# Last half of y in column halves, squares summed in parts, and three spread rows made on the chip: one step of a hybrid decoder on eight cores

## The chip, the cores and the metric

The program runs on the eight NeuronCores of one Trainium2 chip, one launch, the same instructions on each core with other data. Times are device microseconds of the slowest core, from one execution. A core has five engines with their own instruction queues (TensorE or PE, VectorE or DVE, ScalarE or ACT, GpSimd or POOL, SyncE or SP), which meet only through semaphores, and sixteen DMA engines that all its transfers share.

## What is computed

One layer of a decoder over 256 prompt positions and 8 new tokens in each of 8 sample sequences. All is float32. Each core makes the columns of 32 prompt positions and of one sample sequence (40 rows, `NT`), and reads every weight for it.

```python
xn = rmsnorm(x, norm_mix)
xl, gl, q, k, v, z, b_raw, a_raw, u_pool, g_lru, g_dn, g_pool = split_cols(xn @ w_in)
# o_lru: causal conv of xl, gated linear recurrence h, times gelu(gl)
# o_dn:  conv + silu of q, k, v; gated delta rule in chunks of 64; rmsnorm with dn_norm_w; times silu(z)
# o_pool: causal means over 2, 4, 8, 16 positions
merged = (sigmoid(g_lru) * (o_lru @ w_br_lru) + sigmoid(g_dn) * (o_dn @ w_br_dn)
          + sigmoid(g_pool) * (o_pool @ w_br_pool))
x = x + merged @ w_out
x = x + square(relu(rmsnorm(x, norm_mlp) @ w_up)) @ w_down
y = rmsnorm(x, norm_final)
```

The outputs are y and the new states of the three mixers.

## The kernel before

**The stream.** All weights are laid out ahead of time as 272 tiles `A["w"][i]` of 128 x 2048 (1 MB). SP issues them in the order in which TensorE uses them (`ORDER`); `PLAN` names each tile's ring slot, and ahead of an issue SP waits on `tile_used` for the tile that held the slot. There are 8 slots at first; ten more come free one by one, from the fifth tile after gate panel 9 on. A tile is a `group` ("p": half the rows of 256 columns, of k, v or the recurrence's input, used as stationary operand by `prefix_half` for all 264 positions) or a part of a panel ("t", "d": 256 rows by 1024 columns, moving operand of `panel_tile`, 40 rows out). In `panel_tile` the two column halves of 512 go to partitions 0 to 39 and 64 to 103, so a panel is a bank of 104 x 512.

**The order of work.** Each engine's program is written out by hand. TensorE's list at the end of its block says which small products (`kd_t`, `v_t`, `dn_step`, ...) stand between which tiles. `v_t(j)` transposes v of a group and waits for `v_ready`, which VectorE's `v_silu(j)` raises; `kd_t(j)` fills a bank which VectorE's `kd_cols(j)` empties. Behind `kd_cols(3)` VectorE finishes the gelu gate (`GL`), the gate of z (`ZS`, with the delta norm's gain `DNW`) and `v_silu(2)`. `MASK` zeroes the positions ahead of the prompt in `lru_scan`. MASK, DNW and the final gain FG are loaded by ScalarE's queue as full tiles whose rows repeat.

**The MLP.** For each of 8 panels of w_up (`panel(UP + j, ...)`): ScalarE takes relu, VectorE squares it, TensorE transposes it (`hidden_t`), then `down(j)` multiplies it with four tiles for each half d of the output, into banks 0 and 1 over all j.

**The end.** When a half is summed, VectorE adds it to x, squares, reduces to a column of `TF` and multiplies with FG. `fold(2)` adds the two partition groups of the sums on TensorE, `row_rms` makes the reciprocal root (with ScalarE's Sqrt), VectorE and ScalarE scale one half each, and SP and ScalarE store y.

Of the kernel before, what the change touches and what calls it, by code (L numbers as in the profile page):

```python
# [21 lines left out]
P = 128  # L22
# [124 lines left out]
def build(nc, A):  # L147
    with ExitStack() as ctx:
# [118 lines left out]
        gamma_psum, ego_ready = sem("gamma_psum"), sem("e_gamma_own")  # L267
        u_stored, prefix_loaded, pw_loaded = sem("u_stored"), sem("conv_states_loaded"), sem("pool_weights_loaded")
# [64 lines left out]
        def _(sp):  # L333
# [4 lines left out]
            for i in range(NTILES):  # L338
# [38 lines left out]
                sp.dma_start(ring[s][:], A["w"][i]).then_inc(ring_full[s], 16)  # L377
# [98 lines left out]
        def _(act):  # L476
# [18 lines left out]
            for dst, name in ((H0, "lru_h0"), (MASK, "seq_mask"), (BAND, "band"), (DNW, "dn_norm")):  # L495
                load(dst[:], A[name], st_loaded)
# [169 lines left out]
            act.dma_start(FG[:], A["fin_gain"]).then_inc(res_loaded, 16)  # L666
# [41 lines left out]
        def _(dve):  # L708
# [10 lines left out]
            def stt(out, a, s, b, op0, op1):  # L719
                return dve.scalar_tensor_tensor(out=out, in0=a, scalar=s, in1=b, op0=op0, op1=op1)  # L720
# [377 lines left out]
            dve.wait_ge(gth, 1)  # L1098
            link(stt(GL[:], GG[:], 1.0, GL[:], ALU.add, ALU.mult))
# [132 lines left out]
            def residual(p):  # L1232
                dve.wait_ge(tile_used, PANEL_END[OUT + p])
                if p == 0:
                    dve.wait_ge(res_loaded, 32)
# [11 lines left out]
            def row_squares(p):  # L1247
                x = X1[0:104, p * 512:(p + 1) * 512]
                link(tt(HM[0:104, :], x, x, ALU.mult))
                link(dve.tensor_reduce(TF[0:104, 10 + p:11 + p], HM[0:104, :], AX_X, ALU.add))  # L1250

            def row_rms(n, out, done, meanwhile=None):
                link(tt(TF[0:104, 10:11], TF[0:104, 10:11], TF[0:104, 11:12], ALU.add))
                dve.sem_inc(ss_ready, 1)
# [8 lines left out]
            row_squares(0)  # L1263
            residual(1)
            x1_t(1)
            row_squares(1)
            row_rms(8, R2, r2_ready)

# [9 lines left out]
            def gain(p):  # L1278
                x = X1[0:104, p * 512:(p + 1) * 512]
                link(tt(x, x, FG[0:104, p * 512:(p + 1) * 512], ALU.mult))  # L1280

            for p in range(2):
                dve.wait_ge(tile_used, DOWN_END[NPANEL - 1, p])
                x = X1[0:104, p * 512:(p + 1) * 512]
# [630 lines left out]
```

## Time and profile before

| | us |
|---|---|
| median of the runs shown | 916.8 |
| lowest and highest of the runs shown | 902.62, 919.92 |
| profiled execution | 900.28 |
| its span, slowest core (core 7) | 898.5 |
| spans of the eight cores | 893.8 to 898.5 |
| PE busy, DVE busy | 719.4, 261.6 |

The span goes from the first to the last instruction; 1.8 us of the profiled execution lie around it. The profile has 40 slices of the span with each engine's busy tenths, tables of what was issued and landed, and a timeline. Matmuls are pipelined and their ends are modelled; a PE that counts as busy is not at its peak. Since the engines' queues are in order, an instruction that waits holds up what is queued behind it, and the mark in square brackets at a row's end says how long the engine had been idle and what it was waiting for.

### The profile page before, as it was taken

How to read it: one execution, taken by the hardware profiler on the slowest of the kernel's cores; microseconds unless marked ns; L12 is line 12 of the kernel's file. 1: busy time of each engine (PE TensorE's matmuls, PEld its weight loads, DVE VectorE, ACT ScalarE, POOL GpSimd, SP SyncE). 2: the span in 40 equal slices, each digit the busy share in tenths (PEclk: the TensorE clock that was granted, in tenths of full speed). 3: DMA queues.
4: the chain of work that ended last, by engine and by line, in shares of the span. 5: the costliest groups of instructions: out<-in, count | busy, mean ns of one | idle time of the engine just before them, and what ended most of it. 6: DMA issues, size and time to landing. Idle time of an engine off the chain costs nothing.

```text
span 898.5 us, 8615 instructions; the slowest of 8 cores (893.8 to 898.5 us)
## 1 busy us (share of the span) xinstructions
PE 719.4 (80%) x3568; PEld 308.3 (34%) x3568; DVE 261.6 (29%) x590; ACT 94.2 (10%) x144; POOL 109.8 (12%) x172
## 2 busy tenths in 40 slices
PE   5999999998899999999979665666566666656664
PEld 4545555554465447655422111111111111111111
DVE  4777635698732331145431100000000000000003
ACT  3132121100000111022320000000000000000000
POOL 1404413404040000545000000000000000000000
PEclk9999999999899999999999999999999999999998
DMA  8999999999999999999999999999999999999993
GB/s 270 327 337 334 338 337 335 335 331 323 326 332 312 337 335 325 333 336 345 325 331 336 343 334 328 341 342 337 320 339 341 342 327 334 343 342 330 335 338 108
DMA packets 44667, 293.49 MB, mean 327 GB/s; under 512 B 7217, under 2 KB 8000, under 8 KB 9556
## 3 DMA queue, kind: packets, MB, share of 16 engines
q1 hardware_dynamic: 39861, 287.61, 95.6%
q10 hardware_dynamic: 4767, 5.33, 1.9%
q8 instruction: 28, 0.46, 0.2%
q14 instruction: 11, 0.09, 0.0%
HBM read 291.22 MB, written 1.70 MB: 326 GB/s over the span
## 4 chain that ended last, share of the span: by engine, by line
DMA 53%; PE 39%; DVE 6%; ACT 1%; issue 1%; SPq 0%; ACTq 0%; DVEq 0%
DMA b<-in_w 53%; PE main L1303 32%; PE aux L1303 6%; DVE b L713 3%; PE aux L1369 1%; DVE b L1022 1%; DVE b L720 1%; DVE b L727 0%; DVE b L716 0%; DVE b L1169 0%; ACT L628 0%; SPq L377 0%; DVE b L873 0%; ACT b L628 0%; ACT b L618 0%
## 5 line engine op out<-in xcount | busy, mean ns | idle before, releaser
L1303 PE MATMUL main<-b,b 128*40 128x512 f32 (+2 forms) x2752 | 652.8, 547 | 166.7 <-DMA b<-in_w 160.7
L1303 PEld LDWEIGHTS main<-b,b 128*40 128x40 f32 (+2 forms) x2752 | 254.5, 139 | 519.4 <-issue 255.4
L713 DVE TENSOR_TENSOR b<-b 104x512 f32<-104x512 f32 (+8 forms) x37 | 22.2, 599 | 327.6 <-ACT b L688 326.2
L713 DVE TENSOR_TENSOR b<-b,b 128x528 f32<-128x528 f32 (+31 forms) x134 | 73.4, 548 | 15.9 <-DMA b<-in_x 9.0
L1303 PE MATMUL aux<-b,b 32*32 32x32 f32 (+15 forms) x670 | 59.3, 282 | 6.4 <-DVEq L1043 3.5
L1303 PEld LDWEIGHTS aux<-b,b 128*128 128x128 f32 (+10 forms) x670 | 40.3, 137 | 40.8 <-issue 28.4
L447 POOL TENSOR_TENSOR b<-b,b 128x534 f32<-128x534 f32 x30 | 43.0, 1432 | 2.4
L444 POOL TENSOR_TENSOR b<-b,b 128x534 f32<-128x534 f32 x10 | 10.7, 1074 | 258.0 <-DVE b L713 229.6
L446 POOL TENSOR_TENSOR b<-b,b 128x534 f32<-128x534 f32 x30 | 33.7, 1122 | 2.4
L713 DVE TENSOR_TENSOR b<-main,b 128x512 f32<-128x512 f32 (+1 forms) x24 | 9.2, 428 | 71.0 <-PE main L1303 71.0
L720 DVE SCALAR_TENSOR_TENSOR b<-b,b 128x534 f32<-128x534 f32 (+9 forms) x39 | 21.1, 561 | 12.7 <-ACT b L628 4.4
L695 ACT ACTIVATE b<-aux 128x320 f32<-128x320 f32 x8 | 3.5, 438 | 197.6 <-PE aux L1369 197.6
L713 DVE TENSOR_TENSOR b<-b,main 104x512 f32<-104x512 f32 x4 | 2.8, 688 | 66.3 <-PE main L1303 66.3
L727 DVE RECIPROCAL b<-b 128x528 f32<-128x528 f32 (+4 forms) x9 | 18.3, 2032 | 11.5 <-ACT b L486 11.5
L688 ACT ACTIVATE b<-main,b 104x512 f32<-104x512 f32 x8 | 5.5, 689 | 132.1 <-PE main L1303 132.1
L720 DVE SCALAR_TENSOR_TENSOR b<-aux,b,b 128x128 f32<-128x128 f32 (+3 forms) x38 | 9.5, 310 | 30.5 <-PE aux L1303 30.4
L1369 PEld LDWEIGHTS aux<-b,b 104*128 104x128 f32 (+2 forms) x98 | 10.1, 142 | 18.9 <-issue 16.8
L486 ACT ACTIVATE b<-b 128x528 f32<-128x528 f32 (+4 forms) x9 | 4.1, 455 | 113.7 <-DVEq L725 113.7
L1369 PE MATMUL aux<-b,b 104*128 104x104 f32 (+2 forms) x98 | 14.8, 273 | 0.1
L618 ACT ACTIVATE b<-aux,b 128x267 f32<-128x267 f32 x16 | 7.7, 486 | 66.8 <-PE aux L1303 66.8
L515 ACT ACTIVATE b<-main,b 104x512 f32<-104x512 f32 (+1 forms) x11 | 7.4, 686 | 66.4 <-PE main L1303 66.4
L713 DVE TENSOR_TENSOR b<-aux,b 128x512 f32<-128x512 f32 (+5 forms) x12 | 6.8, 574 | 25.5 <-PE aux L1369 14.3
(122 smaller groups left out, 207.8 us busy)
## 6 DMA issues: line engine op xcount, KB each, us to landing
b<-in_w SPq DMA_DIRECT2D x272, 1024.0 KB, 29.6
b<-in_x SPq DMA_DIRECT2D x1, 1056.0 KB, 13.0
b<-in_pool_w ACTq DMA_DIRECT2D x1, 1024.0 KB, 12.0
b<-in_x SPq DMA_DIRECT2D x2, 264.0 KB, 6.4
b<-in_x SPq DMA_DIRECT2D x1, 528.0 KB, 10.8
b<-in_s_in ACTq DMA_DIRECT2D x1, 512.0 KB, 9.7
b<-in_gates ACTq DMA_DIRECT2D x2, 256.0 KB, 54.1
out_p_out<-b ACTq DMA_DIRECT2D x2, 256.0 KB, 11.8
```

The costliest lines, as they stand in the source:

```text
L444: ch.link(pool.tensor_tensor(out, x[:, :, 0:NC], k, ALU.mult))
L446: ch.link(pool.tensor_tensor(tmp, x[:, :, w:w + NC], k, ALU.mult))
L447: ins = pool.tensor_tensor(out, out, tmp, ALU.add)
L515: return act.activation(dst[0:rows, :], mb(2 + n % 2)[0:rows, :], func, scale=scale[0:rows, :])
L618: act.activation(dst, ax((3, 1)[i % 2], 0, NC), ACT.Tanh, scale=0.5, bias=bias).then_inc(gate_evac, 1)
L688: act.activation(HR[0:104, :], mb(2 + j % 2)[0:104, :], ACT.Relu, scale=R2[0:104, :]) \
L713: return dve.tensor_tensor(out, a, b, op)
L720: return dve.scalar_tensor_tensor(out=out, in0=a, scalar=s, in1=b, op0=op0, op1=op1)
L727: link(dve.reciprocal(y, y))
L1022: link(dve.stream_shuffle(rows, g3(D32[:], BL)[:, :, j + 1:BL], [j] * BL))
L1303: return pe.matmul(out, a, b, start=start, stop=stop)
L1369: return pe.transpose(out, src, ident[0:rows, 0:rows])
```

## The change

Three things change. The final gain, the mask and the delta norm's gain are loaded as single rows, and TensorE spreads them over the partitions as a product with ones (`mask_rows`, `final_gain`), from where VectorE copies them. The last half of the output (d = 1 of the last panel) is computed in two column halves of 2 x 256 by `last_tile`, in banks 2 and 3, and its last tile comes in two transfers. The squares are summed by the instruction that makes them, into one column of TF for each part, and `fold` adds the parts in PSUM.

```diff
@@ sync
-                sp.dma_start(ring[s][:], A["w"][i]).then_inc(ring_full[s], 16)
+                if i < NTILES - 1:
+                    sp.dma_start(ring[s][:], A["w"][i]).then_inc(ring_full[s], 16)
+            sp.dma_start(ring[s][:, 0:TILE // 2], A["w"][NTILES - 1][:, 0:TILE // 2]).then_inc(ring_full[s], 16)
+            sp.dma_start(ring[s][:, TILE // 2:], A["w"][NTILES - 1][:, TILE // 2:]).then_inc(last_half, 16)
@@ scalar
-            for dst, name in ((H0, "lru_h0"), (MASK, "seq_mask"), (BAND, "band"), (DNW, "dn_norm")):
-                load(dst[:], A[name], st_loaded)
+            load(H0[:], A["lru_h0"], st_loaded)
+            load(BAND[:], A["band"], st_loaded)
+            load(MASK[0:1, :], A["seq_mask"][0:1, :], st_loaded)
+            load(DNW[0:1, :], A["dn_norm"][0:1, :], st_loaded)
...
-            act.dma_start(FG[:], A["fin_gain"]).then_inc(res_loaded, 16)
+            for r in (0, 64):
+                act.dma_start(FG[r:r + 1, :], A["fin_gain"][r:r + 1, :]).then_inc(fg_loaded, 16)
@@ vector
             dve.wait_ge(gth, 1)
+            dve.wait_ge(rows_psum, 1)
+            dve.tensor_copy(MASK[:], ax(3, 0, NC))
+            dve.tensor_copy(DNW, ax(3, 512 - P, P)).then_inc(mask_ready, 1)
             link(stt(GL[:], GG[:], 1.0, GL[:], ALU.add, ALU.mult))
...
-            def row_squares(p):
-                x = X1[0:104, p * 512:(p + 1) * 512]
-                link(tt(HM[0:104, :], x, x, ALU.mult))
-                link(dve.tensor_reduce(TF[0:104, 10 + p:11 + p], HM[0:104, :], AX_X, ALU.add))
+            def row_squares(lo, hi, col):
+                x = X1[0:104, lo:hi]
+                stt(HM[0:104, 0:hi - lo], x, 1.0, x, ALU.mult, ALU.mult, TF[0:104, col:col + 1]).then_inc(ss_ready, 1)
...
             row_rms(8, R2, r2_ready)
+            for p in range(2):
+                dve.wait_ge(fg_psum, p + 1)
+                dve.tensor_copy(half_w(FG, p, 104), ax(2, r1=104)).then_inc(fg_ready, 1)
...
-            for p in range(2):
-                dve.wait_ge(tile_used, DOWN_END[NPANEL - 1, p])
-                x = X1[0:104, p * 512:(p + 1) * 512]
-                if p == 0:
-                    dve.wait_ge(ht_psum, NPANEL)
-                link(tt(x, x, mb(p)[0:104, :], ALU.add))
-                row_squares(p)
-                if p == 0:
-                    gain(0)
-            row_rms(9, R3, r3_ready, lambda: gain(1))
+            def add_down(lo, hi, ps, tiles, col):
+                dve.wait_ge(tile_used, tiles)
+                x = X1[0:104, lo:hi]
+                link(tt(x, x, ps[0:104, :], ALU.add))
+                row_squares(lo, hi, col)
...
+            x = half_w(X1, 1, 104)
+            link(tt(x, x, mb(1)[0:104, :], ALU.add))
+            add_down(0, 512, mb(0), DOWN_END[NPANEL - 1, 0], 13)
+            gain(0, 512)
+            add_down(512, 768, mb(2, 0, 256), NTILES - 2, 14)
+            gain(512, 768)
+            add_down(768, PANEL, mb(3, 0, 256), NTILES, 15)
+            row_rms(9, R3, r3_ready, lambda: gain(768, PANEL))
@@ tensor
+            def mask_rows():
+                pe.wait_ge(st_loaded, 16 * 5)
+                pe.wait_ge(xt_full, 1)
+                mm(ax(3, 0, NC), ones[0:1, :], MASK[0:1, :])
+                mm(ax(3, 512 - P, P), ones[0:1, :], DNW[0:1, :]).then_inc(rows_psum, 1)
...
-            prefix_half(7, 0, {1: lambda: kd_t(2, 7), 5: lambda: kd_t(3, 8)})
+            prefix_half(7, 0, {1: lambda: kd_t(2, 7), 5: lambda: kd_t(3, 8), 7: mask_rows})
...
+            def last_tile(t):
+                w = next_tile()
+                half, k0 = t // 2, t % 2 * 4
+                if k0 == 0:
+                    pe.wait_ge(t_evac[half], UP // 2 + NPANEL // 2)
+                for kb in range(4):
+                    if t == 3 and kb == 2:
+                        pe.wait_ge(last_half, 16)
+                    for c in range(2):
+                        ins = mm(mb(2 + half, 0, 256)[64 * c:64 * c + NT, :], of(HT[(NPANEL - 1) % 2])(k0 + kb),
+                                 w[:, kb * 512 + c * 256:kb * 512 + (c + 1) * 256], k0 + kb == 0, k0 + kb == 7)
+                ins.then_inc(tile_used, 1)
...
-            fold(2)
+            fold(5, 15, False, True)
```

TensorE's rows around the new products behind the first half of group 7, before and after. The names are those of the tiles that an instruction writes and reads, with a number of their own; b_64 is k, b_67 is v, b_153 the ones, b_150 the mask, b_130 the delta norm's gain. Before:

```order
L1369 MATMUL aux<-b_152,b_64 128x128 x4
L1303 MATMUL main<-b_57,b_49 128x264 x4
L1303 MATMUL main<-b_50,b_57 40x512 x4
L1369 MATMUL aux<-b_152,b_67 128x128 x4
L1303 MATMUL main<-b_51,b_57 40x512 x4
```

After:

```order
L1387 MATMUL aux<-b_152,b_64 128x128 x4
L1321 MATMUL main<-b_57,b_49 128x264 x4
L1321 MATMUL aux<-b_150,b_153 128x267
L1321 MATMUL aux<-b_130,b_153 128x128
L1321 MATMUL main<-b_50,b_57 40x512 x4
L1387 MATMUL aux<-b_152,b_67 128x128 x4
L1321 MATMUL main<-b_51,b_57 40x512 x4
```

The two products of one row stand one tile ahead of the transposes of v (`v_t(2)`, the row with b_67).

VectorE's rows at the same place; b_82 are the columns that `kd_cols` writes, b_67 is v. Before:

```order
L713 TENSOR_TENSOR b_82<-aux,b_159 128x512 x4
L720 SCALAR_TENSOR_TENSOR b_142<-b_128,b_142 128x320
L720 SCALAR_TENSOR_TENSOR b_141<-b_70,b_141 104x512
L720 SCALAR_TENSOR_TENSOR b_141<-b_141,b_130 104x512
L720 SCALAR_TENSOR_TENSOR b_67<-b_79,b_78 128x512
L720 SCALAR_TENSOR_TENSOR b_68<-b_79,b_78 128x16
```

After:

```order
L721 TENSOR_TENSOR b_82<-aux,b_159 128x512 x4
L1108 COPY b_150<-aux 128x267
L1109 COPY b_130<-aux 128x128
L728 SCALAR_TENSOR_TENSOR b_142<-b_128,b_142 128x320
L728 SCALAR_TENSOR_TENSOR b_141<-b_70,b_141 104x512
L728 SCALAR_TENSOR_TENSOR b_141<-b_141,b_130 104x512
L728 SCALAR_TENSOR_TENSOR b_67<-b_79,b_78 128x512
L728 SCALAR_TENSOR_TENSOR b_68<-b_79,b_78 128x16
```

The two copies, which wait for TensorE's new products, stand ahead of the gate of gl (b_142), of the gate of z (b_141) and of v.

VectorE's rows at the end, from the last half's addition to the root; b_58 is x, b_59 the gain, b_80 the squares, b_167 the columns of sums. Before:

```order
L713 TENSOR_TENSOR b_58<-b_58,main 104x512
L713 TENSOR_TENSOR b_80<-b_58 104x512
L1250 TENSOR_REDUCE b_167<-b_80 104x1
L713 TENSOR_TENSOR b_167<-b_167 104x1
L713 TENSOR_TENSOR b_58<-b_58,b_59 104x512
L716 TENSOR_SCALAR b_167<-aux 104x1
```

After, for the last two parts:

```order
L721 TENSOR_TENSOR b_58<-b_58,main 104x256
L728 SCALAR_TENSOR_TENSOR b_80,b_167<-b_58 104x256
L721 TENSOR_TENSOR b_58<-b_58,b_59 104x256
L721 TENSOR_TENSOR b_58<-b_58,main 104x256
L728 SCALAR_TENSOR_TENSOR b_80,b_167<-b_58 104x256
L721 TENSOR_TENSOR b_58<-b_58,b_59 104x256
L724 TENSOR_SCALAR b_167<-aux 104x1
```

The separate reduction and the addition of two sums are gone, and behind the last tile stand rows of half the width.

## Rows read from the trace of the kernel before

**Rows 1.** The page: busy tenths of the sixteen DMA engines in 40 slices.

```profile
DMA  8999999999999999999999999999999999999993
```

**Rows 2.** By stretch, core 7: PE, PEld, DVE, ACT, POOL busy, PEclk, DMA share, GB/s.

```profile
470.00:880.00 410.00, 268.80 (x1142) 62.67 (x1138) 12.32 (x25) 9.22 (x17) 0.00 (x0) 0.99 1.00 336
880.00:890.00 10.00, 7.67 (x32) 1.62 (x32) 2.34 (x4) 0.00 (x0) 0.00 (x0) 1.00 0.17 70
```

**Rows 3.** Timeline near 500 us; then DMA issues of 455 to 600 us.

```profile
504.75 1.92 PE L1303 MATMUL main<-b,b 128*40 128x512 f32 x8 [1.13 <-DMA b<-in_w]
...
b<-in_w SPq DMA_DIRECT2D x48, 1024.0 KB, 33.8
```

**Rows 4.** Timeline of the end, core 7: start, duration, engine, line, operation.

```profile
885.19 1.92 PE L1303 MATMUL main<-b,b 128*40 128x512 f32 x8 [0.57 <-DMA b<-in_w]
...
887.64 1.92 PE L1303 MATMUL main<-b,b 128*40 128x512 f32 x8 [0.53 <-DMA b<-in_w]
...
889.68 0.69 DVE L713 TENSOR_TENSOR b<-b,main 104x512 f32<-104x512 f32 x1 [7.59 <-PE main L1303]
890.41 0.69 DVE L713 TENSOR_TENSOR b<-b 104x512 f32<-104x512 f32 x1
...
891.85 0.16 DVE L713 TENSOR_TENSOR b<-b 104x1 f32<-104x1 f32 x1
...
892.13 0.51 PE L1303 MATMUL aux<-b,b 104*104 104x1 f32 x2 [2.57 <-DVEq L1254]
892.16 0.69 DVE L713 TENSOR_TENSOR b<-b,b 104x512 f32<-104x512 f32 x1
892.89 0.16 DVE L716 TENSOR_SCALAR b<-aux 104x1 f32<-104x1 f32 x1
...
895.09 0.34 ACTq L704 DMA_DIRECT2D out_y<-b  x1
```

**Rows 5.** DMA issues of the whole span: count, KB each, us to landing.

```profile
b<-in_fin_gain ACTq DMA_DIRECT2D x1, 512.0 KB, 15.2
...
b<-in_seq_mask ACTq DMA_DIRECT2D x1, 133.5 KB, 14.7
b<-in_params ACTq DMA_DIRECT2D x1, 101.0 KB, 3.2
...
b<-in_dn_norm ACTq DMA_DIRECT2D x1, 64.0 KB, 19.7
```

**Rows 6.** VectorE's groups by form: busy us, mean ns of one.

```profile
L720 DVE SCALAR_TENSOR_TENSOR b<-b,b 128x512 f32<-128x512 f32 x8 | 5.5, 690 | 3.0 <-ACT b L502 2.9
...
L1001 DVE COPY b<-aux 104x256 f32<-104x256 f32 x1 | 0.4, 425 | 1.7 <-PE aux L1303 1.7
```

**Rows 7.** VectorE's timeline: kd_cols(3), and the five instructions behind it.

```profile
269.85 0.69 DVE L713 TENSOR_TENSOR b<-aux,b 128x512 f32<-128x512 f32 x1 [3.31 <-PE aux L1369]
270.46 2.75 DVE L720 SCALAR_TENSOR_TENSOR b<-b,b 128x320 f32<-128x320 f32 x5
```

**Rows 8.** TensorE's timeline at the same place.

```profile
263.43 1.95 PE L1303 MATMUL main<-b,b 128*128 128x264 f32 x8
...
269.65 3.79 PE L1303 MATMUL main<-b,b 128*128 128x264 f32 x16
273.37 0.66 PE L1369 MATMUL aux<-b,b 128*128 128x128 f32 x4
```

**Rows 9.** Stretch 270 to 275 us on cores 7, 5 and 0, in this order.

```profile
270.00:275.00 5.00, 5.00 (x26) 2.24 (x26) 3.79 (x7) 0.00 (x0) 0.00 (x0) 1.00 0.82 242
270.00:275.00 5.00, 5.00 (x26) 2.84 (x25) 3.25 (x6) 0.00 (x0) 0.00 (x0) 1.00 0.62 234
270.00:275.00 5.00, 5.00 (x38) 1.48 (x36) 0.44 (x2) 0.00 (x0) 0.00 (x0) 1.00 1.00 378
```

**Rows 10.** TensorE's longest wait before 300 us; the granted clock of its stretch.

```profile
230.73 1.92 PE L1303 MATMUL aux<-b,b 32*32 32x32 f32 x64 [3.54 <-DVEq L1043]
...
225.00:250.00 25.00, 21.46 (x247) 12.38 (x243) 17.82 (x76) 0.00 (x0) 0.00 (x0) 0.86 1.00 326
```

More of the change, by code:

```diff
@@ L717, in ts, with stt @@
                     dve.tensor_scalar(out, a, s1, None, op0)
-            def stt(out, a, s, b, op0, op1):
-                return dve.scalar_tensor_tensor(out=out, in0=a, scalar=s, in1=b, op0=op0, op1=op1)
+            def stt(out, a, s, b, op0, op1, total=None):
+                return dve.scalar_tensor_tensor(out=out, in0=a, scalar=s, in1=b, op0=op0, op1=op1, accum_out=total)
             def rsqrt(n, src, v, y, t, out, mean, gain=None):
@@ L1664, in x1_t, with fold, fold_x1, final_gain @@
                 panel_t(2 + p, X1[:, p * 512:(p + 1) * 512], NT).then_inc(x1t_psum, 1)
-            def fold(n):
+            def fold(n, col, first, last):
                 pe.wait_ge(ss_ready, n)
+                ins = mm(ax(3, 504, 1, 0, 104), FOLD[0:104, 0:104], TF[0:104, col:col + 1], first, last)
+                if last:
+                    ins.then_inc(fold_psum, 1)
+            def fold_x1():
                 pe.wait_ge(x1t_ready, 2)
-                mm(ax(3, 504, 1, 0, 104), FOLD[0:104, 0:104], TF[0:104, 10:11]).then_inc(fold_psum, 1)
+                fold(1, 10, True, False)
+                fold(2, 11, False, True)
+            def mask_rows():
[3 more added lines that the diff above has]
+                mm(ax(3, 512 - P, P), ones[0:1, :], DNW[0:1, :]).then_inc(rows_psum, 1)
+            def final_gain(p):
+                if p == 0:
+                    pe.wait_ge(fg_loaded, 32)
+                    pe.wait_ge(x1t_ready, 1)
+                else:
+                    pe.wait_ge(fg_ready, 1)
+                for r in (0, 64):
+                    ins = mm(ax(2, 0, 512, r, r + NT), ones[r:r + 1, 0:NT], FG[r:r + 1, p * 512:(p + 1) * 512])
+                ins.then_inc(fg_psum, 1)
             pe.wait_ge(ident_ready, 1)
@@ L1752, in down @@
                     for t in range(4):
-                        panel_tile(d, lambda k: of(HT[j % 2])(k - 8 * j), 8 * j + 2 * t, NT, FF // P, 8 * j + 2 * t)
+                        if j == NPANEL - 1 and d == 1:
+                            last_tile(t)
+                            if t == 1:
+                                fold(3, 13, True, False)
+                            if t == 2:
+                                fold(4, 14, False, False)
+                            continue
+                        panel_tile(d, lambda k: of(HT[j % 2])(k - 8 * j), 8 * j + 2 * t, NT, FF // P - 8 * d, 8 * j + 2 * t)
                         if j == NPANEL - 2 and d == 0 and t == 1:
@@ L1757, in _ @@
             pe.wait_ge(x1t_ready, 1)
-            panel(UP, of(X1T), NT, KD, {1: lambda: x1_t(1), 3: lambda: pe.wait_ge(x1t_ready, 2), 5: lambda: fold(1)})
+            panel(UP, of(X1T), NT, KD, {1: lambda: x1_t(1), 3: lambda: pe.wait_ge(x1t_ready, 2), 5: lambda: (fold_x1(), final_gain(0)), 7: lambda: final_gain(1)})
             for j in range(1, NPANEL):
@@ L1784, in tile_stream @@
             group((K0, V0, XL0)[i // 4] + i % 4 * 256, t)
+        elif kind == "d" and i == (NPANEL - 1, 1):
+            x = w_down[i[0] * PANEL + 512 * (t % 2):i[0] * PANEL + 512 * (t % 2 + 1), PANEL:2 * PANEL].reshape(4, P, 2, 2, 256)
+            tiles.append(x[:, :, :, t // 2].transpose(1, 0, 2, 3).reshape(P, TILE))
         elif kind == "d":
```

19 lines of the change are left out of this document (11 added, 8 removed).

## Prediction

> **What bounds the kernel now.** I read the page first: the line of the sixteen DMA engines stands at 9 in nearly every slice [rows 1]. Then a table by stretches: from 470 to 880 us the DMA share is 1.00 at 336 GB/s while PE is busy 268.80 of 410 us; between 880 and 890 the share falls to 0.17 and PE still works [rows 2]. So the time is the weight stream, plus what is left after its last bytes. Two more things are to be seen. After about 500 us PE waits for a tile before each group of products, here 1.13 us, and a tile is issued 33.8 us before it lands, so at 3.1 us a tile (1.05 MB at 336 GB/s) some ten of them are queued [rows 3]; an engine that is late by a few us there delays no transfer. The timeline of the end shows the rest: the last two tiles start 2.45 us apart, eight matmuls take 1.92 us, and from VectorE's first addition at 889.68 to the first step of the reciprocal root at 892.89 it is 3.21 us; then come the root, the final scaling and the store of y, issued at 895.09 [rows 4], which the change leaves as they are. The profiled execution is 900.28 us, 898.5 of them its span; the sum is made against it. It lies 16.5 us under the median of the runs shown, 916.8, and 2.3 under their lowest.
>
> **Bytes.** The loads of fin_gain, seq_mask and dn_norm move 512.0, 133.5 and 64.0 KB [rows 5]. After the change four single rows of 9.5 KB together take their place. 700 KB, 0.717 MB, less at 336 GB/s [rows 2] is 2.13 us. They share the sixteen engines with the weights, which never rest, so each byte left out brings the next tile forward. Fin_gain's part, 0.516 MB or 1.54 us, falls where PE is about to wait for tiles to the end; the other 0.6 us falls in the first 40 us, far ahead of the stretch around 270 us spoken of below. I take all of it, **-2.13**; the bound is -1.5.
>
> **The last tile.** The last half of the output now comes in column halves, and the last tile in two transfers. At 2.45 us a tile [rows 4] its first half lands 1.2 us before the second, and that half's products need half of 1.92, 0.96 us, so they are done. Behind the last bytes stand the other half: **-0.9**, bounded by 0 and -0.96. That the second transfer costs nothing of its own rests on the queue: whole tiles, each a transfer with a completion of its own, follow at 2.45 us with no gap that a fixed charge would leave. A transfer alone does show one: params, 101 KB, took 3.2 us to land [rows 5], of which its bytes explain 0.2 at that pace. The bound is therefore 0 to 3 us; I take 0, as the row of queued tiles is the nearer. The Trainium skill, "DMA: Bandwidth & Descriptors", section "Anatomy of one DMA — SWDGE (gpsimd) path", speaks against the split: it gives each transfer a fixed cost of about 2.0 us, mostly completion. It measured another path of issue; if it were paid behind the last bytes the sum would come to 898.2.
>
> **The sums of squares.** Before, VectorE adds 512 columns, squares them, reduces, adds the two partial sums, and TensorE folds the groups; while it folds, VectorE multiplies 512 columns by the gain, and this ends last (892.16 to 892.89 [rows 4]). After, the last part has 256 columns: an addition, one instruction that squares and sums, then the fold of one column into a sum begun earlier, with a gain of 256 columns beside it. A 104x256 pass takes 425 ns [rows 6], the gap between linked steps is 0.04. From the end of the last sum the fold starts 0.12 later and lasts 0.51 [rows 4], and 0.04 is left to the next step, 0.67 in all; the gain of 256, 0.15 + 0.43 + 0.04 = 0.62, now hides behind it, and would be due next. So 0.43 + 0.04 + 0.43 + 0.67 = 1.57 in place of 3.21: **-1.64**. No row shows the sum output of that instruction. A scalar_tensor_tensor with two f32 inputs from SBUF runs 128x512 in 690 ns [rows 6], the same as the plain passes; to bound the output from above I double the 256 columns, +0.27, and add one 104x1 step, +0.16: -1.2. I stay at the row. The Trainium skill, "Vector Engine (DVE) Microarchitecture Reference", section "7. Points that are easy to get wrong", says that this instruction with two sources from SBUF that are not bf16 runs at half rate. Without the sum output the 690 ns disagree; if it held with it, the sum would be 0.27 more. The parts for columns 0 to 768, their two folds on PE and their gains lie behind earlier tiles, where PE waits 0.5 us and more for each; VectorE has 5 us for each and needs under 2.
>
> **Rows spread by TensorE.** Two products of a single row (267 and 128 columns) go to PE behind the first half of group 7, and two copies to VectorE behind the last kd_cols. Four products of 264 columns took 1.95 us, 0.49 each, so PE pays 0.49 + 0.24 = 0.73. Worse is the order. VectorE ended kd_cols(3) at 270.54 and ran the next five instructions without a pause to 273.21, the last of them the silu of v; PE took up v_t(2) at 273.37 with 0.16 us to spare [rows 7, 8]. After the change VectorE waits at rows_psum until PE has finished its last four products of the group, 1.95 us from 269.65, and the two new ones: 271.6 + 0.73 + 0.12 = 272.4. Two copies (0.43 and 0.3, by 425 ns for 256 columns [rows 6]) end near 273.15; queued behind them are the five instructions of 2.75 us, so v is ready at 275.9. PE arrives at v_t(2) at 274.1 and waits 1.8 us. PE is later by 0.73 + 1.8 = **2.5 us** from there on.
>
> Does this reach the end? PE works without pause here, so the delay frees ring slots later. In 270 to 275 us the stream itself had run low: its share is 0.82 on core 7, 0.62 on core 5, 1.00 on core 0 [rows 9]. On a core where the queue is empty the 2.5 us are paid in full; where a tile of about 3 us is still outstanding, none. From the bounds 0 and 2.5 I take **+0.6** for the slowest core, nearer to core 7's row; it ended last and lost 0.18 of 5 us. Later the same delay meets ten queued tiles [rows 3] and is gone by 500 us.
>
> **At no cost.** Spreading the final gain (two products of 512 columns twice, in pairs, about 0.9 us each time) and its two copies fall into the first panel of w_up; the cover is the wait of 1.1 us a tile and the queued tiles [rows 3]. Without it they would cost 2 us. A second issue of about 0.4 us on ScalarE's queue stands in the recurrence near 443 us, ahead of the same cover. VectorE's second copy puts square(0) back by 2 us; PE wants its result only two tiles later.
>
> **Sum.** -2.13 - 0.9 - 1.64 + 0.6 = -4.1: 900.28 becomes **896.2 us**. Its own range is 895.5 (nothing paid at 270 us) to 900.1 (1.5 + 0 + 1.2 gained, 2.5 paid), widened by 2.3 on each side, the distance of the lowest run shown from the profiled one: 893 to 902.4.
>
> **Rivals.** (1) The second transfer pays a completion of its own behind the last bytes, by the params row up to 2.9: 899.1. Against it stand the queued tiles; for it, that no half tile is in the trace. (2) The bytes bring nothing, because the stream is paced by TensorE's slots after 270 us: 898.3. For it speaks the share of 0.62 on core 5; against it the 1.00 at 336 GB/s from 470 us on [rows 2]. (3) Slower: the new wait of PE on VectorE at 274 us brings the clock down. When PE waited 3.54 us for VectorE at 227, the stretch 225 to 250 had a granted clock of 0.86 [rows 10], so part of it at the lower of the two levels, 1.2 GHz, and 0.14 x 25 = 3.5 us of work were lost. Together with 2.5 that is 6.0 us of delay where the queue is nearly empty; with no cover the time is 900.28 - 4.7 + 6.0 = 901.6. It turns slower once more than 4.7 us of delay reach the stream. Against it: waits of 1.1 us for tiles leave the clock at 0.99 from 470 to 880 us [rows 2, 3], and 1.8 lies nearer to these than to 3.54; the queue would also give some cover. The Trainium skill, "TensorE: Matmul & The Clock Gate", section "HAM oscillation — how this bites in real kernels", describes waits that return the array to half rate in this manner; the row at 227 us agrees.
>
> **Chances.** The forecast 0.65, rival (1) 0.08, (2) 0.09, (3) 0.08; 0.10 for what I haven't seen. All of them lie within 2%, about what a measurement of this kernel can tell from no change. Two of the three runs shown stand at 916.8 and 919.92, so a time taken like the median shown would be 916.8 - 4.1 = 912.7 with the same sum; the range reaches to it: 893 to 913. Faster by over 2%: 0.03; within: 0.94; slower by over 2%: 0.03.
>
> **What would show it.** The three loads gone and about 0.7 MB less read; the last group of matmuls near 1 us behind its wait for the second transfer; 1.5 to 2 us from VectorE's last addition to the root; PE idle for about 1.8 us ahead of v_t(2), with the wait put down to VectorE, and a DMA share near 270 to 285 that is lower than before on the odd cores. I'm wrong if the last landing comes later against the last tile but one than 2.45 us, if the summing instruction takes 0.7, or if the stream's gap at 270 us grows by more than 2.5.

## Result: half a per cent faster, and the profile after

The change takes 901.68 us (median of 23 runs, 895.62 to 964.84), the kernel before 905.71 on the same chip (23 runs, 899.39 to 931.86). The ratio is 0.9946, 95% interval 0.993 to 0.9961: 4.9 us faster, between 3.5 and 6.3. Runs in which some of the cores were disturbed are left out of every ratio, so it isn't the quotient of the medians, and where too few runs are left no ratio is given. The forecast was 4.1 us less than before; 4.1 lies in that interval, and the time in the range. The 896.2 us of the forecast starts from the single execution of 900.28 and belongs beside the profiled execution, not beside the median. The profiled execution takes 898.16 us, its span is 895.4, against 900.28 and 898.5 before.

The page's line of the DMA engines and of what was read, kernel after:

```profile
DMA  9999999999999999999999999999999999999994
...
HBM read 290.50 MB, written 1.70 MB: 326 GB/s over the span
```

The slices read as before [rows 1]; 0.72 MB less is read (291.22 MB before), as the forecast's 0.717. The DMA issues that answer to [rows 5] show where it went:

```profile
b<-in_fin_gain ACTq DMA_DIRECT2D x2, 4.0 KB
...
b<-in_seq_mask ACTq DMA_DIRECT2D x1, 1.0 KB
b<-in_dn_norm ACTq DMA_DIRECT2D x1, 0.5 KB
```

The stretches of core 7, columns as in [rows 2]:

```profile
470.00:880.00 410.00, 271.30 (x1177) 64.34 (x1175) 13.03 (x27) 9.63 (x18) 0.00 (x0) 1.00 1.00 337
880.00:890.00 10.00, 7.84 (x66) 3.96 (x62) 3.44 (x12) 0.00 (x0) 0.00 (x0) 1.00 0.21 85
```

The bound is the same: the engines have no rest from 470 us on, at 337 GB/s. The end of the timeline, core 7:

```profile
881.78 1.93 PE L1321 MATMUL main<-b,b 128*40 128x256 f32 x16 [0.54 <-DMA b<-in_w]
...
884.18 1.93 PE L1321 MATMUL main<-b,b 128*40 128x256 f32 x16 [0.20 <-DMA b<-in_w]
...
886.04 0.34 PE L1321 MATMUL aux<-b,b 104*104 104x1 f32 x2
...
886.32 1.93 PE L1321 MATMUL main<-b,b 128*40 128x256 f32 x16
888.36 0.42 DVE L721 TENSOR_TENSOR b<-b,main 104x256 f32<-104x256 f32 x1 [3.31 <-PE main L1321]
888.82 0.42 DVE L728 SCALAR_TENSOR_TENSOR b<-b 104x256 f32<-104x256 f32 x1
889.17 0.08 DVE L728 DVE_READ_ACCUMULATOR b<-b 104x1 f32 x1
889.17 0.42 DVE L721 TENSOR_TENSOR b<-b,b 104x256 f32<-104x256 f32 x1
...
889.30 0.34 PE L1321 MATMUL aux<-b,b 104*104 104x1 f32 x2 [1.06 <-DVE b L728]
889.76 0.16 DVE L724 TENSOR_SCALAR b<-aux 104x1 f32<-104x1 f32 x1 [0.17 <-PE aux L1321]
...
891.96 0.34 ACTq L712 DMA_DIRECT2D out_y<-b  x1
```

Two things answer to [rows 4]. From the first addition (888.36) to the first step of the root (889.76) it is 1.40 us in place of 3.21. And the last tile's sixteen products, at 886.32, wait for nothing and run 1.93 us in one piece: the second transfer had landed when they began or as they ran. So they don't end half a tile behind the last bytes.

Over the eight cores the end can be split into two parts, with the end of the last weight packet taken from the trace's single packets (means of eight cores, us; the last four kernels are those of the experiments):

| kernel | last weight packet | from it to the end of the products | from there to the first store of y |
|---|---|---|---|
| before | 884.21 | 2.28 | 5.29 |
| after | 883.52 | 1.89 | 3.48 |
| new end, loads as before | 885.16 | 1.93 | 3.48 |
| new loads, end as before | 883.82 | 2.30 | 5.29 |
| last tile in one transfer | 883.01 | 2.29 | 3.48 |
| change with full loads | 886.36 | 1.87 | 3.48 |

The means in the last two columns repeat within some 0.05 us; the first one comes from one execution each, and the mean of the cores' spans differs by 0.6 us (one standard deviation, the change) to 1.0 us (the kernel before) from one execution of a kernel to the next. The end gained 0.39 + 1.81 = 2.2 us. The rest of the 4.9 is the stream's: 2.7, between 1.3 and 4.1.

At 270 us (core 7) the new wait stands where [rows 7, 8] had none:

```profile
270.48 1.95 PE L1321 MATMUL main<-b,b 128*128 128x264 f32 x8
...
272.35 0.93 PE L1321 MATMUL aux<-b,b 1*128 1x267 f32 x4
...
273.21 1.92 PE L1321 MATMUL main<-b,b 128*40 128x512 f32 x8
...
273.39 0.44 DVE L1108 COPY b<-aux 128x267 f32<-128x267 f32 x1 [2.02 <-PE aux L1321]
...
273.74 0.28 DVE L1109 COPY b<-aux 128x128 f32<-128x128 f32 x1
273.94 2.75 DVE L728 SCALAR_TENSOR_TENSOR b<-b,b 128x320 f32<-128x320 f32 x5
...
276.74 0.66 PE L1387 MATMUL aux<-b,b 128*128 128x128 f32 x4 [1.61 <-DVE b L728]
```

VectorE waits 2.02 us for the row products, its five instructions follow the two copies, and PE waits 1.61 us for v. Core 7 between 265 and 285 us, first before, then after:

```profile
265.00:285.00 20.00, 20.00 (x109) 10.22 (x108) 5.06 (x9) 0.69 (x1) 0.00 (x0) 1.00 0.96 308
```

```profile
265.00:285.00 20.00, 18.39 (x104) 9.86 (x104) 5.84 (x12) 0.00 (x0) 0.00 (x0) 1.00 0.89 290
```

PE loses 1.61 of 20 us at an unchanged clock of 1.00, and core 7's stream rests 1.4 us more. Over the eight cores the share goes from 0.961 to 0.931, 0.6 us, in one execution of each.

### The profile page after: what moved, and what is told of

Read it like the earlier page. It is cut to its first block, busy times and chain, and to the rows that moved or that the text cites. A ratio compares the mean times of both kernels' runs of the same rounds, so it can differ in the third digit from the quotient of the medians.

```text
span 895.4 us, 8728 instructions; the slowest of 8 cores (890.5 to 895.4 us)
## 1 busy us (share of the span) xinstructions
PE 720.8 (81%) x3618; PEld 312.7 (35%) x3618; DVE 261.3 (29%) x597; ACT 94.2 (11%) x144; POOL 110.5 (12%) x172
## 4 chain that ended last, share of the span: by engine, by line
DMA 48%; PE 41%; DVE 9%; ACT 1%; issue 1%; SPq 0%; ACTq 0%; DVEq 0%
DMA b<-in_w 48%; PE main L1321 35%; PE aux L1321 6%; DVE b L721 4%; DVE b L1030 2%; DVE b L728 1%; PE aux L1387 1%; DVE b L735 0%; DVE b L724 0%; DVE b L1180 0%; DVE b L881 0%; ACT L635 0%; DVE b L1020 0%; ACT b L635 0%; ACT b L625 0%
## 5 line engine op out<-in xcount | busy, mean ns | idle before, releaser
L1321 PE MATMUL main<-b,b 128*40 128x512 f32 (+3 forms) x2784 | 651.3, 541 | 159.2 <-DMA b<-in_w 153.2
L1321 PEld LDWEIGHTS main<-b,b 128*40 128x40 f32 (+2 forms) x2784 | 257.8, 139 | 507.2 <-issue 254.8
L721 DVE TENSOR_TENSOR b<-b 104x512 f32<-104x512 f32 (+8 forms) x31 | 19.1, 616 | 322.7 <-ACT b L696 321.4
L1321 PE MATMUL aux<-b,b 32*32 32x32 f32 (+16 forms) x688 | 62.7, 285 | 7.8 <-DVEq L1051 6.5
L1321 PEld LDWEIGHTS aux<-b,b 32*32 32x32 f32 (+11 forms) x688 | 41.6, 137 | 43.9 <-issue 29.6
L721 DVE TENSOR_TENSOR b<-b,main 104x512 f32<-104x512 f32 (+1 forms) x6 | 3.6, 599 | 65.9 <-PE main L1321 65.9
L1030 DVE STREAM_SHUFFLE b<-b 128x496 f32<-128x496 f32 (+30 forms) x31 | 13.6, 438 | 0.0
```

Of the source, the lines that this page charges most:

```text
L721: return dve.tensor_tensor(out, a, b, op)
L1030: link(dve.stream_shuffle(rows, g3(D32[:], BL)[:, :, j + 1:BL], [j] * BL))
L1321: return pe.matmul(out, a, b, start=start, stop=stop)
```

## Experiments

The theory behind them is the prediction's: four terms, each at its place. The rivals are that the bytes bring nothing, that a transfer pays its own completion, and that the wait costs the clock. After the result one question came to these: why the split gave 0.4 us and not 0.9. Either the second transfer has a price, or PE's own steps, and not the landing, set the last tile. Where an expectation uses letters for theories, they stand for the accounts whose numbers it gives beside them.

### The new wait taken away

The row products go behind `kd_t(2)`, ahead of the first half's products, and the copies behind `kd_cols(2)`, where VectorE has time.

```diff
                 kd_cols(j, 5 + j)
+                if j == 2:
+                    dve.wait_ge(rows_psum, 1)
+                    dve.tensor_copy(MASK[:], ax(3, 0, NC))
+                    dve.tensor_copy(DNW, ax(3, 512 - P, P)).then_inc(mask_ready, 1)
 
             dve.wait_ge(gth, 1)
-            dve.wait_ge(rows_psum, 1)
-            dve.tensor_copy(MASK[:], ax(3, 0, NC))
-            dve.tensor_copy(DNW, ax(3, 512 - P, P)).then_inc(mask_ready, 1)
...
-            prefix_half(7, 0, {1: lambda: kd_t(2, 7), 5: lambda: kd_t(3, 8), 7: mask_rows})
+            prefix_half(7, 0, {1: lambda: (kd_t(2, 7), mask_rows()), 5: lambda: kd_t(3, 8)})
```

> The change, with the two row products moved on TensorE to behind kd_t(2) and the two copies on VectorE to behind kd_cols(2), where VectorE was idle for 3.3 us. Theory A (the wait is paid): TensorE's wait of 1.6 us ahead of v_t(2) is gone, 0.9 us of products stay, the DMA share between 270 and 285 us rises, and the time falls by 0.6 us (0 to 1.6) against the change: ratio to before near 0.994. Rival B (the queued tiles cover the wait): the wait goes, the stream and the time stay as in the change, 0.9946 within its interval.

Measured: ratio to the kernel before 0.9938 [0.9912, 0.9963]. The trace has the products at their new place, and PE finds v ready:

```profile
263.22 0.93 PE L1322 MATMUL aux<-b,b 1*128 1x267 f32 x4
...
264.19 0.43 DVE L1107 COPY b<-aux 128x267 f32<-128x267 f32 x1 [0.17 <-PE aux L1322]
...
271.90 0.66 PE L1388 MATMUL aux<-b,b 128*128 128x128 f32 x4
```

The wait of 1.61 us is gone, and the mean DMA share of 265 to 285 us is 0.9625, about that of before (0.961). It would seem that the 0.6 us are given back, but the share itself scatters. Four more kernels below have this wait, 1.61 us on each core at a clock of 1.00: their shares are 0.9625 (loads alone), 0.9525 (two tiles split), 0.946 (last tile in one transfer) and 0.9375 (full loads). The new end alone doesn't have it, and stands at 0.949. The means, 0.946 of five with the wait and 0.958 of three without, lie 0.2 us apart, which is within the scatter. So the runs don't show what the wait costs the stream, if anything; the two intervals overlap, so the times can't show it either.

### The wait made longer

The row products go one tile later, directly ahead of `v_t(2)`.

```diff
-            prefix_half(7, 0, {1: lambda: kd_t(2, 7), 5: lambda: kd_t(3, 8), 7: mask_rows})
-            in_part(7, 2, 8, {2: lambda: v_t(2, 9), 4: lambda: kds_t(10)})
+            prefix_half(7, 0, {1: lambda: kd_t(2, 7), 5: lambda: kd_t(3, 8)})
+            in_part(7, 2, 8, {2: lambda: (mask_rows(), v_t(2, 9)), 4: lambda: kds_t(10)})
```

> The change, with the two row products one tile later on TensorE, right ahead of v_t(2), so VectorE gets them 1.9 us later and TensorE's wait there grows from 1.6 to about 3.5 us. Theory A (the wait is paid as far as the queued tiles don't cover it, about one tile of 3 us): the DMA engines idle 1 to 2 us more between 270 and 290 us and the time is 1 to 2 us above the change, ratio 0.9965; if the wait also brings the clock down, as rival 3 of the prediction has it, TensorE loses up to 3.5 us more, the ratio comes near 1.0 and the stretch shows a granted clock under 1. Rival B (covered): as the change, 0.9946.

Measured: ratio 0.9992 [0.9968, 1.0015], so all of the gain is gone. PE's timeline of core 7, then cores 4 and 7 between 275 and 280 us (the clock is the third number from the end):

```profile
268.09 0.60 PE L1387 MATMUL aux<-b,b 128*128 128x128 f32 x4
...
276.64 1.11 PE L1387 MATMUL aux<-b,b 128*128 128x128 f32 x4 [3.46 <-DVE b L728]
277.68 4.74 PE L1321 MATMUL main<-b,b 128*40 128x512 f32 x16
```

```profile
275.00:280.00 5.00, 5.00 (x14) 1.09 (x12) 0.56 (x1) 0.00 (x0) 0.00 (x0) 0.51 0.54 174
...
275.00:280.00 5.00, 3.36 (x10) 1.32 (x12) 2.21 (x5) 0.00 (x0) 0.00 (x0) 0.66 0.71 279
```

After a wait of 3.46 us core 4 works the whole stretch at 0.51, the lower of the two levels (1.2 GHz), and the eight cores lie between 0.50 and 0.84. On core 7 the four transposes take 1.11 us in place of 0.66, the next sixteen products 4.74 in place of 3.63. Against the change that is 1.85 of wait and 1.56 of slower work more: 2.54 + 3.41 = 5.95 us of delay. Over the eight cores the slower work of these two groups is between 1.4 and 3.0 us. The sum is near the 6.0 that rival (3) had set down, but by other parts: the rival had 2.5 of delay at a wait of 1.8, and 3.5 of slower work. The mean DMA share of 265 to 285 us falls to 0.819, 2.2 us below the change's. By the ratios it is 0.0046 x 905.7 = 4.2 us slower than the change, with an uncertainty of 2.5.

### The new end alone

The change with the three loads in full and without the row products and their copies.

```diff
-            load(MASK[0:1, :], A["seq_mask"][0:1, :], st_loaded)
-            load(DNW[0:1, :], A["dn_norm"][0:1, :], st_loaded)
+            for dst, name in ((H0, "lru_h0"), (MASK, "seq_mask"), (BAND, "band"), (DNW, "dn_norm")):
+                load(dst[:], A[name], st_loaded)
...
-            for r in (0, 64):
-                act.dma_start(FG[r:r + 1, :], A["fin_gain"][r:r + 1, :]).then_inc(fg_loaded, 16)
+            act.dma_start(FG[:], A["fin_gain"]).then_inc(res_loaded, 16)
...
-            dve.wait_ge(rows_psum, 1)
...
```

> Only the end is changed: column halves, last tile in two transfers, squares summed in parts; gain, mask and delta norm are loaded in full as before and no rows are spread. Theory A, by the trace of the change: from the last bytes of the stream to the issue of y 5.6 us in place of 7.8, so 2.2 us less than before, ratio 0.9976, with the read bytes and TensorE's time at 270 us unchanged. Rival B, by the prediction: 2.5 us less, 0.9972. Rival C: the end gives less, because a shorter end meets the engine that lands last at another moment: 1 us or less, 0.999.

Measured: ratio 0.9965 [0.9945, 0.9986], 3.2 us faster (1.3 to 5.0), which leaves out rival C's 1 us or less and doesn't tell the other two accounts apart. The table above gives 2.28 + 5.29 - 1.93 - 3.48 = 2.2 us of it at the end: the end's share of the change doesn't depend on the loads.

### The loads alone

The kernel before with rows, row products and copies of the change; squares, column halves and the split stay as before. Parts of the difference to the change:

```diff
-                stt(HM[0:104, 0:hi - lo], x, 1.0, x, ALU.mult, ALU.mult, TF[0:104, col:col + 1]).then_inc(ss_ready, 1)
...
+                link(tt(HM[0:104, :], x, x, ALU.mult))
+                link(dve.tensor_reduce(TF[0:104, 10 + p:11 + p], HM[0:104, :], AX_X, ALU.add))
...
+                link(tt(TF[0:104, 10:11], TF[0:104, 10:11], TF[0:104, 11:12], ALU.add))
...
-            sp.dma_start(ring[s][:, TILE // 2:], A["w"][NTILES - 1][:, TILE // 2:]).then_inc(last_half, 16)
+                sp.dma_start(ring[s][:], A["w"][i]).then_inc(ring_full[s], 16)
```

> Only the loads are changed: single rows of gain, mask and delta norm, spread by TensorE at the change's places; the end is as before. Theory A, by the prediction: 2.1 us of bytes less, 0.6 paid for the wait: 1.5 us less than before, ratio 0.9983, and the last bytes of the stream 1.5 us earlier on the mean of the cores. Rival B: the wait of 2.5 us is paid in full and eats the bytes: 0.999 to 1.001. Rival C: the timing of the change, 4.9 us less than before, less the 2.2 us of the end leaves 2.7 us: 0.997.

Measured: no ratio, as two of the six runs are left, 898.93 and 900.13 us. Twelve of the kernel before on the same chip have a mean of 903.5 and a standard deviation of 1.6, so the loads alone are 4.0 us faster, give or take 2.6. That leaves out rival B, whose best was 0.9 us; it can't tell A's 1.5 from C's 2.7. The execution of 898.93 has the end of before, 2.30 + 5.29 us, and its last packet at 883.82; of that time one execution says little, being uncertain by 0.6 to 1.0.

### The change with full loads

Only the bytes come back; the row products, the copies and the wait stay.

```diff
-            load(MASK[0:1, :], A["seq_mask"][0:1, :], st_loaded)
-            load(DNW[0:1, :], A["dn_norm"][0:1, :], st_loaded)
+            for dst, name in ((H0, "lru_h0"), (MASK, "seq_mask"), (BAND, "band"), (DNW, "dn_norm")):
+                load(dst[:], A[name], st_loaded)
...
-            for r in (0, 64):
-                act.dma_start(FG[r:r + 1, :], A["fin_gain"][r:r + 1, :]).then_inc(fg_loaded, 16)
+            act.dma_start(FG[:], A["fin_gain"]).then_inc(fg_loaded, 16)
```

> The change, but gain, mask and delta norm loaded in full as before; TensorE and VectorE spread the rows all the same and overwrite them. So the bytes are back and the waits stay. Theory A (the bytes count in full): 2.1 us above the change, ratio 0.997, the last bytes of the stream near 885.4 us on the mean of the cores, where the change and the two kernels with its stream had 883.0 to 883.5. Rival B (the bytes bring nothing and the stream of the change was shorter for another reason): ratio 0.9946 and 883.3.

Measured: no ratio; the profiled execution is 903.93 us. Its last weight packet ends at 886.36 in the mean of the cores, 2.8 us later than the change's. The direction is that of the bytes; the size, 2.8 beside 2.1, is within the scatter.

### Still fewer bytes

To test the price of a byte on a larger lever: x_rows isn't loaded (GpSimd writes zeros instead), and of the stores of p_out and s_out only the first row is made, 1.56 MB in all.

```diff
+            pool.wait_ge(tile_used, GROUP_END[11])
+            pool.memset(X1[:], 0.0).then_inc(res_loaded, 16)
...
-                act.dma_start(A["p_out"][:, half * 512:(half + 1) * 512], half_w(BT, half)).then_inc(p_stored, 16)
+                act.dma_start(A["p_out"][0:1, half * 512:(half + 1) * 512], half_w(BT, half, 1)).then_inc(p_stored, 16)
...
-                act.dma_start(A["s_out"][:, half * 512:(half + 1) * 512], half_w(SIN, half)).then_inc(s_stored, 16)
+                act.dma_start(A["s_out"][0:1, half * 512:(half + 1) * 512], half_w(SIN, half, 1)).then_inc(s_stored, 16)
...
-            act.dma_start(X1[:], A["x_rows"]).then_inc(res_loaded, 16)
```

> The change, with less other traffic: the residual rows of x are not loaded (GpSimd writes zeros in their place), and of the two states p_out and s_out only one row of 128 is stored. That leaves out 1.56 MB more, 2.2 times the change's 0.72. Theory A (every byte beside the weights costs its share at 336 GB/s): 4.7 us less than the change, ratio 0.9894, and the last bytes of the stream 4.7 us earlier on the mean of the cores. Rival B (the stream is paced by the ring's slots, bytes bring nothing): as the change, 0.9946. In between, the part of the bytes that counts is read off.

Measured: ratio 0.9893 [0.985, 0.9936], lowest 890.34 us. Against the change's 0.9946 it is 0.0053 x 905.7 = 4.8 us for 1.56 MB, 4.64 by 336 GB/s. The difference is uncertain by 4.1 us, which leaves out zero: bytes taken from other loads and stores do shorten the span, and rival (2) falls. The mean of the eight cores scatters less: 886.1 us in three runs of this kernel, 892.8 in six runs on the same chip of the kernel with both the early rows and two split tiles (below), whose end is 0.4 us shorter. That is 6.7 us less, give or take 1.6. So the bytes bring no less than the rate says, and perhaps more; why more, the runs don't show. Loads, stores and their issues weren't tried apart.

### The last tile in one transfer

```diff
-                if i < NTILES - 1:
-                    sp.dma_start(ring[s][:], A["w"][i]).then_inc(ring_full[s], 16)
-            sp.dma_start(ring[s][:, 0:TILE // 2], A["w"][NTILES - 1][:, 0:TILE // 2]).then_inc(ring_full[s], 16)
-            sp.dma_start(ring[s][:, TILE // 2:], A["w"][NTILES - 1][:, TILE // 2:]).then_inc(last_half, 16)
+                sp.dma_start(ring[s][:], A["w"][i]).then_inc(ring_full[s], 16)
...
-                    if t == 3 and kb == 2:
-                        pe.wait_ge(last_half, 16)
```

> The change, with the last tile in one transfer as before; all else as in the change. Theory A, by the prediction: the half products come back behind the last bytes, 0.9 us more than the change. Theory B, by the trace of the change, where TensorE starts the last tile just as its last bytes arrive and runs through: the two transfers are worth only about 0.4 us, the landing's own delay, and the time from the last bytes to the issue of y is 6.0 us in place of 5.6; ratio 0.995.

Measured: ratio 0.9922 [0.989, 0.9954]; an interval of this width can't tell 0.4 us. The trace can (core 5):

```profile
883.24 1.93 PE L1318 MATMUL main<-b,b 128*40 128x256 f32 x16 [0.23 <-DMA b<-in_w]
...
885.69 1.93 PE L1318 MATMUL main<-b,b 128*40 128x256 f32 x16 [0.25 <-DMA b<-in_w]
```

In one piece, the last tile's products start 2.45 us behind the ones before and wait 0.25 for the landing; in two, 886.32 - 884.18 = 2.14 us behind and wait for nothing: 0.31 us by these rows, and 2.29 - 1.89 = 0.40 by the table's means, as theory B had it. So the split gains, and a second transfer has no price that would eat the gain up.

### The last two tiles in two transfers

```diff
-                if i < NTILES - 1:
+                if i < NTILES - 2:
                     sp.dma_start(ring[s][:], A["w"][i]).then_inc(ring_full[s], 16)
...
+                    sp.dma_start(ring[s][:, 0:TILE // 2], A["w"][i][:, 0:TILE // 2]).then_inc(ring_full[s], 16)
+                    sp.dma_start(ring[s][:, TILE // 2:], A["w"][i][:, TILE // 2:]).then_inc(last_halves[i - NTILES + 2], 16)
...
-                    if t == 3 and kb == 2:
-                        pe.wait_ge(last_half, 16)
+                    if t >= 2 and kb == 2:
+                        pe.wait_ge(last_halves[t - 2], 16)
```

> The change, with the last tile but one in two transfers too. Theory B (behind the last bytes TensorE, not the landing, was the bound: it came from the tile before and its fold): now TensorE has half of the tile before done early, the last tile's first half is done before the second lands, and the prediction's 0.96 us of half products stand behind the landing: from the last bytes to the end of the products 1.3 us in place of 1.9, to the issue of y 4.8 in place of 5.4; time 0.6 us less than the change. Theory A (the landing is the bound in the change already): no difference.

Measured: ratio 0.9952 [0.9915, 0.9988]. From the last packet to the end of the products it is now 1.55 us, 0.34 less than with one where theory B had 0.6; the time isn't told apart from the change's. Core 1:

```profile
881.49 1.93 PE L1323 MATMUL main<-b,b 128*40 128x256 f32 x16 [0.53 <-DMA b<-in_w]
...
883.62 1.93 PE L1323 MATMUL main<-b,b 128*40 128x256 f32 x16
...
885.48 0.34 PE L1323 MATMUL aux<-b,b 104*104 104x1 f32 x2
885.75 1.93 PE L1323 MATMUL main<-b,b 128*40 128x256 f32 x16
```

Both split tiles start 2.13 us behind the one before. So 2.13 us, products and the fold of one column, is PE's own pace there, and each tile split lets PE catch up 2.45 - 2.13 = 0.32 us with the landing. This is the measured 0.34.

### Both, and four tiles

The first has the early rows and two split tiles, the second the early rows and all four tiles of the last half in two transfers (the edits shown, with `NTILES - 4` and four semaphores).

> The change, with the row products early as in the first experiment and the last two tiles in two transfers each. If both theories hold their gains add up: stream 0.6 to 1.6 us shorter, end 0.6 us shorter: 1.2 to 2.2 us less than the change, ratio 0.9922 to 0.9933. Rival: only the end's 0.6 us, 0.994.

Measured: ratio 0.9948 [0.9925, 0.997]; from the last packet to the end of the products 1.52 us. The time isn't told apart from the change's.

> The change, with the row products early as in the first experiment and all four tiles of the last output half in two transfers each. Theory B (TensorE steps of 2.13 us, a tile of 1.93 and a fold, against 2.45 us of landing; each tile taken up by halves brings TensorE some 1 us ahead, until the last landing is the bound): from the last bytes to the end of the products 1.3 us (0.35 landing, 0.96 products), against 1.9 in the change and 1.55 with two tiles split; to the issue of y 4.8 us. Rival: TensorE stays the bound, 1.5 us as with two. With the stream of the first experiment the time is 1.2 to 2.2 us under the change, ratio 0.9922 to 0.9933.

Measured: no ratio. The end is in the trace all the same; core 3, whose span is 891.9 us:

```profile
881.18 1.06 PE L1324 MATMUL main<-b,b 128*40 128x256 f32 x8 [0.17 <-DMA b<-in_w]
...
882.45 1.06 PE L1324 MATMUL main<-b,b 128*40 128x256 f32 x8
...
883.66 1.06 PE L1324 MATMUL main<-b,b 128*40 128x256 f32 x8 [0.15 <-DMA b<-in_w]
```

Here is at last what the prediction had drawn: the half tile waits for its own transfer, and only half the products, 1.06 us, stand behind it. From the last packet to the end of the products it is 1.45 us in the mean (1.3 was expected), 0.44 less than in the change, 0.84 less than with no split. From the last packet to the start of the products that wait for it, it is 1.45 - 1.06 = 0.39 us for a half tile and 2.29 - 1.93 = 0.36 for a whole one, so the landing of a half transfer costs what a whole one's does, to 0.03 us.

One core shows the same with a single split tile, core 1 of the execution with full loads:

```profile
879.20 1.93 PE L1318 MATMUL main<-b,b 128*40 128x256 f32 x16 [0.71 <-DMA b<-in_w]
...
881.40 1.06 PE L1318 MATMUL main<-b,b 128*40 128x256 f32 x8
882.68 1.06 PE L1318 MATMUL main<-b,b 128*40 128x256 f32 x8 [0.22 <-DMA b<-in_w]
```

Here the last tile's second half comes 882.68 - 879.20 = 3.48 us behind the tile before, not 2.45. PE, which is at the last tile after 2.20 us, waits for it, and the products end 1.47 us behind the last packet, where the other seven cores have 1.90 to 1.96. The kernel is the same on all eight, so it is the time between landings, set against PE's own, that decides what one split brings.

## Why the prediction was right, and where it missed

**Bytes, -2.13: right, and not sized better than to about 1 us.** The three loads are gone and 0.72 MB less is read. In the trace the packets of ScalarE's queue take 16.96 us of the sixteen engines' time before and 14.56 after (means of the eight cores), 2.40 less. With the wait's part the forecast for the stream was -1.5. What is left of the ratio's 4.9 when the end is taken off is 2.7 (1.3 to 4.1); the last weight packet comes 0.7 us earlier in one execution of each, and the mean of four executions with the change's stream (after, last tile whole, two split, loads alone; 883.0 to 883.8) is 1.3 below the mean of the two with the old one (884.2 and 885.2). The kernel with the loads alone is 4.0 faster (1.4 to 6.6). 1.5 lies among these, at their lower end. That a byte is worth at least its time at 336 GB/s rests on the lever of 1.56 MB: 4.8 us by the ratios, give or take 4.1, and 6.7 by the mean of the cores, to 4.64. Rival (2) is out.

**Last tile, -0.9: this step failed, at -0.4.** The prediction said that the first half lands 1.2 us ahead of the second and that "that half's products need half of 1.92, 0.96 us, so they are done". They weren't. PE came to the last tile late, not early: the tile before it had landed whole, its products and the fold end only at about 886.3, which is when the last bytes land, and then all 1.93 us still lay ahead. PE's own way through a tile stood in no term: 2.13 us with the fold of one column behind it, against a landing every 2.45, so that a tile split lets it catch up 0.32. The bound stood in [rows 4]: the wait of 0.53 us ahead of the last tile is all that PE could have won by starting it earlier. One, two and four tiles split give 0.40, 0.74 and 0.84 us, and with four the step holds as written, with 1.06 us a half and not 0.96. With one it held only where the last half came 3.48 us behind the tile before, on one core of the kernel with full loads.

**No price of the second transfer: right.** Rival (1) had 2.9 us for it. With one split the products end sooner behind the last packet, not later, by 0.40, and with four splits the last half tile waits 0.15 to 0.22 us for its transfer and starts 0.39 behind the last packet, where a whole tile starts 0.36 behind it. The Trainium skill, "DMA: Bandwidth & Descriptors", section "Anatomy of one DMA — SWDGE (gpsimd) path", has 2.0 us for each transfer, on another path of issue; behind queued transfers the trace has none of it.

**Squares, -1.64: right, measured -1.81.** The steps from the addition to the root take 1.40 us and not 1.57: the fold lasts 0.34 where 0.51 was taken. The unknown, the sum output, costs one instruction of 0.08 us, which begins before the squaring pass ends (889.17 to 889.25, the pass to 889.24), and the gain of 256 columns runs beside it and the fold. The Trainium skill, "Vector Engine (DVE) Microarchitecture Reference", section "7. Points that are easy to get wrong", says that this instruction runs at half rate with two sources from SBUF that aren't bf16; the trace disagrees, with the output too: 0.42 us for 256 columns, as for the plain addition, and 0.69 for 512 in the tail of the other half. The halved columns and the summing instruction weren't tried apart; the rows alone tell their shares.

**Wait at 270 us, +0.6: PE's delay right, its price not shown.** PE's delay is 0.93 + 1.61 = 2.54 us where 0.73 + 1.8 was forecast: the row products cost more, the wait less. What of it the stream pays stays open. Before and after differ by 0.6 us of idle stream, but five kernels with the wait and three without differ by 0.2, within their scatter, and the kernel without the wait doesn't stand apart from the change in time. The reading by core failed as well: the prediction looked for a lower share on the odd cores, and from before to after core 5, which had run lowest, rises from 0.89 to 0.97, while the even cores 0, 2 and 6 fall from 1.01, 1.00 and 0.99 to 0.95, 0.90 and 0.92.

**Rival (3): a real mechanism, not at this wait.** The clock stayed at 1.00 on all cores after 1.61 us and fell after 3.46, with 5.95 us of delay on core 7 and the whole gain lost. Of the delay 1.56 is slower work, 1.4 to 3.0 over the cores, where the rival had 3.5. That the row products stand one tile ahead of `v_t(2)`, and not directly before it, is worth 4.2 us here, give or take 2.5. The Trainium skill, "TensorE: Matmul & The Clock Gate", section "HAM oscillation — how this bites in real kernels", describes such waits, there for a transfer, and the trace of the late rows agrees.

**At no cost: right.** The products of one row by 512 columns take 1.05 us at 513 us, and the stream doesn't notice (its share was 1.01 before, too):

```profile
513.22 1.05 PE L1321 MATMUL aux<-b,b 1*40 1x512 f32 x4
```

```profile
500.00:525.00 25.00, 22.18 (x104) 5.83 (x100) 3.94 (x12) 1.33 (x3) 0.00 (x0) 1.00 1.01 340
```

The sum came out nearer than its terms, and in part by luck: the split's missing 0.5 is made up by 0.2 from the squares and by a stream that gave 2.7 by the ratio (1.3 to 4.1) in place of 1.5, and the runs can't tell how much of this is bytes and how much a wait that may cost less than 0.6. The lower end of the prediction's own range, 895.5, is 895.6 by its terms. The runs don't settle either whether the kernels with the early rows or more split tiles are faster than the change: with more split tiles the end is 0.34 to 0.44 us shorter by the trace, and the ratios that there are overlap with the change's own.

## What to carry to other kernels

At the end of a stream, set the consumer's own time for a tile beside the time between landings before splitting the last transfer: only when the consumer already waits for most of a landing does half a tile come off the end; otherwise each further tile that is split brings the difference of the two. The wait ahead of the last tile in the timeline is the bound of the first. Where a small product is added ahead of a chain of another engine, move it so far ahead that the engine that comes back for the result finds it ready, because a wait that also lowers the clock costs more than itself (3.46 us here, and 1.4 to 3.0 of slower work).

## What the runs showed that was not expected

- The two products of a single row, 267 and 128 columns in float32 pairs, took 0.93 us together, 0.2 more than by the columns of wider products (1.95 us for four of 264).
- The sum output of VectorE's squaring pass is read out by a separate instruction of 0.08 us, which overlaps the pass, while the pass itself keeps its time.
- A wait of 1.61 us of PE left the granted clock at 1.00; one of 3.46 us brought it to between 0.50 and 0.84 over the stretch of 275 to 280 us, and the work behind it took 1.4 to 3.0 us longer.
- Eight products of 256 columns, half a tile, take 1.06 us, not half of the 1.93 of sixteen.
